# The norm of each attention head: squares summed by two single-pass products, root and reciprocal for logarithm and exponential

### What is the reference?

```python
def rmsnorm(x, g, eps=EPS):
    return x * lax.rsqrt(jnp.mean(x * x, axis=-1, keepdims=True) + eps) * g

def diff_attention(h, w_in, lam, subln_g, w_out, rel_table, lambda_init):
    q, k, v = jnp.split(h @ w_in, 3, axis=-1)      # 8 heads; q and k in two maps of 64 each
    ...
    p = jax.nn.softmax(logits, axis=-1)
    p = p[:, :, 0] - lam_full * p[:, :, 1]
    o = jnp.einsum('bqhk,bkhd->bqhd', p, v)
    o = rmsnorm(o, subln_g, SUBLN_EPS) * (1.0 - lambda_init)
    return o.reshape(B, S, D_MODEL) @ w_out
```

### What does the change do?

The squares are written to PSUM, rounded to float32r by ScalarE (`sq_hi`), and VectorE subtracts to get the rest (`sq_lo`). Two float32r products with a rounded matrix of ones sum them. ScalarE then takes the square root, loads the exponential's table, and VectorE takes the reciprocal. The last piece of the conditioning sum is kept ahead of the new subtraction, and what follows it stands behind.

```diff
         ones = sb("ones", [P, P])
+        ones_r = sb("ones_r", [P, P], F32R)
         big = cursor[0]
...
         o_sq = at("o_sq", [P, S], F32, offset_of["pad_v"])
+        sq_hi = at("sq_hi", [P, S], F32R, offset_of["pad_v"])
+        sq_lo = at("sq_lo", [P, S], F32R, offset_of["rms"])
 
...
         rel_out, rel_back, store = sem("rel_out"), sem("rel_back"), sem("store")
-        ones_ready = sem("ones_ready")
+        ones_ready, ones_rounded = sem("ones_ready"), sem("ones_rounded")
         pool_mean = sem("pool_mean")
...
         pt_hi_done = sem("pt_hi_done")
-        o_copied, o_squared, ms_read, o_inv = sem("o_copied"), sem("o_squared"), sem("ms_read"), sem("o_inv")
+        sq_hi_done, sq_lo_done = sem("sq_hi_done"), sem("sq_lo_done")
+        o_copied, o_squared, ms_read = sem("o_copied"), sem("o_squared"), sem("ms_read")
         pad_ready, silu_done, a_hi_done = sem("pad_ready"), sem("silu_done"), sem("a_hi_done")
...
 
-        EPS5, NEG_LAM, SUB_G, EPS6, LSUM, LEXP, TABLE = 0, 1, 2, 3, 4, 6, 50
+        EPS5, NEG_LAM, SUB_G, EPS6, LSUM, LEXP, TABLE, TABLE_SQRT = 0, 1, 2, 3, 4, 6, 50, 51
         GATE_COL = 40
...
 
-                nc.scalar.activation(sm(TABLE), ones[:, 0:1], function)
+                nc.scalar.activation(sm(TABLE_SQRT if function == ACT.Sqrt else TABLE), ones[:, 0:1], function)
 
...
                 hi_of_h(0, m)
+
+            act.wait_ge(ones_ready, 1)
+            nc.scalar.activation(ones_r[:], ones[:], ACT.Copy).then_inc(ones_rounded, 1)
 
...
                 act.wait_ge(o_normed, lin(it, c + 1, 2))
-                nc.scalar.activation(o_sq[:], psum[:, OB], ACT.Square).then_inc(o_squared, 1)
+                nc.scalar.activation(psum[:, OB], psum[:, OB], ACT.Square).then_inc(o_squared, 1)
+                act.wait_ge(o_squared, lin(it, c + 1, 2))
+                nc.scalar.activation(sq_hi[:], psum[:, OB], ACT.Copy).then_inc(sq_hi_done, 1)
                 if next_qk:
                     copy_v(it, c + 1)
                 for m in range(EARLY if isinstance(it, int) and c == 0 else 0):
                     o_high(m)
-                load_table(ACT.Ln)
+                load_table(ACT.Sqrt)
                 act.wait_ge(ms_done, lin(it, c + 1, 2))
-                nc.scalar.activation(o_sq[:], psum[:, OB], ACT.Ln, bias=sm(EPS5),
+                nc.scalar.activation(o_sq[:], psum[:, OB], ACT.Sqrt, bias=sm(EPS5),
                                      scale=1.0 / (2 * HD)).then_inc(ms_read, 1)
                 act.wait_ge(ms_read, lin(it, c + 2, 2))
-                nc.scalar.activation(o_sq[:], o_sq[:], ACT.Exp, scale=-0.5).then_inc(o_inv, 1)
+                if next_qk:
+                    load_table(ACT.Exp)
 
...
 
+            pe.wait_ge(ones_rounded, 1)
+
             def attention_steps(it, c):
...
                 def mean_square():
-                    pe.wait_ge(o_squared, lin(it, c + 1, 2))
-                    nc.tensor.matmul(psum[:, OB], ones[:], o_sq[:], start=True, stop=True).then_inc(ms_done, 1)
+                    pe.wait_ge(sq_lo_done, lin(it, c + 1, 2))
+                    nc.tensor.matmul(psum[:, OB], ones_r[:], sq_hi[:], start=True, stop=False)
+                    nc.tensor.matmul(psum[:, OB], ones_r[:], sq_lo[:], start=False, stop=True).then_inc(ms_done, 1)
 
...
 
-                def rest_of_ada():
-                    ada(3)
+                def ada_out():
                     dve.wait_ge(ada_mm, lin(it, CH0 + c + 1, 2))
...
                 if not lows:
-                    rest_of_ada()
+                    ada(3)
+                dve.wait_ge(sq_hi_done, lin(it, c + 1, 2))
+                V.tensor_tensor(sq_lo[:], psum[:, OB], f(sq_hi[:]), ALU.subtract).then_inc(sq_lo_done, 1)
+                if not lows:
+                    ada_out()
                 if next_qk:
                     logits(it, c + 1, 0)
                 for m in range(EARLY if isinstance(it, int) and c == 0 else 0):
                     o_low(m)
                 dve.wait_ge(o_copied, lin(it, c + 1, 2))
-                dve.wait_ge(o_inv, lin(it, c + 1, 2))
+                dve.wait_ge(ms_read, lin(it, c + 2, 2))
+                V.reciprocal(o_sq[:], o_sq[:]).then_inc(dve_step, own.tick())
+                dve.wait_ge(dve_step, own.now())
                 o_g = tile_of(o_t, lin(it, c, 2))
                 V.scalar_tensor_tensor(out=o_g, in0=o_g, scalar=sm(SUB_G), in1=o_sq[:],
                                        op0=ALU.mult, op1=ALU.mult).then_inc(o_normed, 1)
                 if lows:
                     o_low(HEADS - 1)
-                    rest_of_ada()
+                    ada(3)
+                    ada_out()
 
             logits(0, 0, 0)
-            own.loop(24)
+            own.loop(26)
             with dve.Fori(0, 3) as it:
```

### What did one profiled run look like?

How to read it: one execution, slowest core, us unless ns; L and a number is a source line. 1 busy time by engine, 2 the same in 40 slices (tenths; PEclk the granted TensorE clock), 3 DMA queues, 4 the chain that set the end, 5 groups by cost and what they waited for, 6 DMA issues and landing times.

```text
span 1263.1 us, 16845 instructions
## 1 busy us (share of the span) xinstructions
PE 1231.2 (97%) x5504; PEld 983.2 (78%) x5504; DVE 706.3 (56%) x1160; ACT 564.0 (45%) x896; POOL 531.3 (42%) x265
## 2 busy tenths in 40 slices
PE   8999999989999999999999999999999999999996
PEld 6877777667888888888888777577888888888884
DVE  5677767753766633346887899972533333340002
ACT  4356566644544334442224665662544444442221
POOL 2333322123443344454442688644344444454440
PEclk7899999999999999999998999999999999999998
DMA  9744443222455532236773222113233332232321
GB/s 360 234 136 146 149 166 116 101 100 67 160 184 189 166 100 99 88 105 226 243 242 100 96 68 67 33 34 100 67 100 100 100 100 91 91 107 93 106 77 66
DMA packets 45639, 157.04 MB, mean 124 GB/s; under 512 B 5536, under 2 KB 5792, under 8 KB 45600
## 3 DMA queue, kind: packets, MB, share of 16 engines
q1 hardware_dynamic: 44928, 156.21, 36.9%
q10 hardware_dynamic: 672, 0.34, 0.1%
HBM read 154.10 MB, written 2.42 MB: 124 GB/s over the span
## 4 chain that ended last, share of the span: by engine, by line
PE 83%; DVE 10%; issue 2%; ACT 2%; DMA 1%; SPq 0%; DVEq 0%; ACTq 0%
PE psum L917 25%; PE psum L918 24%; PE psum L919 24%; DVE psum L1754 3%; PE psum L1245 2%; PE psum L947 2%; PE psum L928 1%; DMA ada_first<-ada_w 1%; DVE psum L1480 1%; DVE pt_lo L1489 1%; PE psum L1074 1%; DVE acc L1331 1%; DVE psum L1355 1%; PE psum L1270 1%; PE psum L1101 1%
## 5 line engine op out<-in xcount | busy, mean ns | idle before, releaser
L502 POOL TENSOR_TENSOR w_lo<-w_raw,w_hi 128x1024 fp32r<-128x1024 f32 (+1 forms) x192 | 456.1, 2391 | 677.1 <-ACT w_hi L589 677.1
L917 PE MATMUL psum<-h_hi,w_hi 128*128 128x512 f32 x1152 | 465.9, 404 | 4.3 <-DVE x L1584 2.2
L919 PE MATMUL psum<-h_hi,w_lo 128*128 128x512 f32 x1152 | 452.0, 392 | 0.0
L918 PE MATMUL psum<-h_lo,w_hi 128*128 128x512 f32 x1152 | 451.8, 392 | 0.0
L917 PEld LDWEIGHTS psum<-h_hi,w_hi 128*128 128x128 f32 x1152 | 219.0, 190 | 54.6 <-issue 7.6
L919 PEld LDWEIGHTS psum<-h_hi,w_lo 128*128 128x128 f32 x1152 | 218.2, 189 | 46.9
L918 PEld LDWEIGHTS psum<-h_lo,w_hi 128*128 128x128 f32 x1152 | 218.9, 190 | 45.5 <-issue 3.4
L589 ACT ACTIVATE w_hi<-w_raw 128x1024 fp32r<-128x1024 f32 (+1 forms) x192 | 195.8, 1032 | 84.7 <-DMA w_raw<-w_tiles 84.6
L917 PE MATMUL psum<-a_hi,w_hi 128*128 128x512 f32 x352 | 137.1, 389 | 0.9 <-issue 0.9
L919 PE MATMUL psum<-a_hi,w_lo 128*128 128x512 f32 x352 | 137.0, 389 | 0.0
L918 PE MATMUL psum<-a_lo,w_hi 128*128 128x512 f32 x352 | 137.0, 389 | 0.0
(11 more groups left out here) (185 smaller groups left out, 1331.6 us busy)
## 6 DMA issues: line engine op xcount, KB each, us to landing
w_raw<-w_tiles SPq DMA_DIRECT2D x160, 512.0 KB, 3.3
ada_buf<-ada_w SPq DMA_DIRECT2D x32, 512.0 KB, 3.3
w_raw<-w_tiles SPq DMA_DIRECT2D x32, 448.0 KB, 3.1
ada_late<-ada_w SPq DMA_DIRECT2D x28, 512.0 KB, 5.3
ada_mid<-ada_w SPq DMA_DIRECT2D x20, 512.0 KB, 4.6
ada_first<-ada_w SPq DMA_DIRECT2D x16, 512.0 KB, 10.0
x<-x_in SPq DMA_DIRECT2D x4, 512.0 KB, 7.0
bias<-rel_scratch SPq DMA_DIRECT2D x8, 256.0 KB, 6.5
```

The lines of the kernel that those rows point to most:

```text
L502: nc.gpsimd.tensor_tensor(w_lo[:, slot, 0:k], w_raw[:, (ph.tile + l) % 2, 0:k], f(w_hi[:, slot, 0:k]), ALU.subtract).then_inc(lo_done, 1)
L917: nc.tensor.matmul(dst, w_hi[:, slot, k], rhs_hi, start=first, stop=False)
L918: nc.tensor.matmul(dst, w_hi[:, slot, k], rhs_lo, start=False, stop=False)
L919: return nc.tensor.matmul(dst, w_lo[:, slot, k], rhs_hi, start=False, stop=last)
```

### What were the times without the change?

| what | value |
|---|---|
| time, median of 3 runs | 1266.55 us (1265.33 to 1268.99) |
| profiled execution: its own time, its span | 1264.87 us, 1263.1 us |
| TensorE (PE) busy | 1231.2 us, 97% of the span |
| VectorE (DVE) busy | 706.3 us, 56% |
| ScalarE (ACT) busy | 564.0 us, 45% |
| GpSimd (POOL) busy | 531.3 us, 42% |
| granted TensorE clock, mean | 0.98 |
| chain that ended last | PE 83%, DVE 10%, issue 2%, ACT 2%, DMA 1% |

### Faster or slower?

New time over old: 1.0117, so slower.

The changed kernel takes 1281.46 us, the median of 4 runs (1276.83 to 1282.77), against 1266.59 us before: 1.0117 times as long, with a 95% interval of 1.0095 to 1.0139. The change makes the kernel slower by about 15 us. These are the top of the changed kernel's page and its chain that ended last; the execution shown here took 1276.83 us.

The account below looks back on a forecast made before the run. TensorE, almost gapless in attention, bounds the kernel, waiting once a head for VectorE's logits. Seven hand-overs cost 15 us, the last head about 2 beyond its 1.2 us stall; stated total 1266.5 + 14.5 = 1281 us, between 1263 and 1290.

Parts of the forecast that it names:

- The reciprocal's length decides: On VectorE, ahead of o_t's scaling and the next logits: about 7 ns an element, an estimated 3.7 us for 512.
- Up to 1.56 us of reciprocal is hidden: VectorE was free at 138.55 and idle 1.56 us until 140.11; a reciprocal up to that length costs nothing.
- A hand-over between heads loses 2.1 us, seven of them 15 us: Between heads, VectorE's logits come 2.1 us later and hold TensorE's score product back as long; 15 us over seven.
- the early gain of TensorE is absorbed by the later wait: In each hand-over, the gain from the cheaper sum vanishes in the score product's wait for VectorE's logits.
- the one that was named: The score product at 144.35, said to wait for VectorE's logits and be held back 2.1 us.
- The last head adds its stall of 1.2 us and about 2 more: Last head: stall of about 1.2 us with less work in between; its scaling, gating the output projection, adds about 2.
- The sum of 14.5 us: Total loss forecast for the whole kernel: about 1266.5 + 14.5 = 1281 us.
- the 3.2 us of saved products: On TensorE, two single-pass products gain 0.4 us a head, 3.2 over eight.
- the 12 us that the prediction gave for a reciprocal of 3.3 us: Alternative total: if the reciprocal takes 3.3 us, the sum of losses is nearer 12.
- The two single-pass products save 0.4 us a head: TensorE's sum of squares in each head: about 0.46 us instead of about 0.86, a gain of 0.4.

### Why was the prediction right?

The prediction was 1281 us, for 14.5 us of loss; the changed kernel took 1281.46, and 1279.62 us in a second comparison. The main cause of the measured outcome is the reciprocal that moves onto VectorE, 3.35 us long and ahead of the logits for which TensorE's next score product waits. With half of it (1.75 us) the kernel took 1267.39 us and with none 1266.85, against 1266.86 before the change.

**The reciprocal's length decides.** Right, and its size was luck. It was put at 3.7 us, about 7 ns an element, from a narrow one (158 ns for 2 elements, against 144 ns for one element of a plain product), and 3.35 us was measured. The 14 ns between those rows are no rate: in the same trace a plain addition of 4 elements takes as long as the reciprocal of 2.

```profile
L1537 DVE TENSOR_TENSOR mod<-psum,prm 128x4 f32 x6 | 1.0, 162 | 9.4 <-PE psum L928 9.4
```

The three lengths measured, 1.75 us for 256 columns, 2.85 for 432 and 3.35 for 512, give 6.25 ns a column, where VectorE's subtraction out of PSUM takes 0.55 us for 384 and 0.69 for 512 columns, about 1.1 ns a column. The page "VectorE: DVE Perf Modes" of the Trainium skill, section "Walkthrough: the 8-slice pipeline in each mode", says that reciprocal divides iteratively with a repeat count of 8. The traces agree that it is slower than one pass: a column costs about 6 times what it does in the subtraction.

**Up to 1.56 us of reciprocal is hidden.** Right in kind. VectorE idled for 1.56 us before its scaling (1.96 us once the sum is split); a reciprocal of 1.75 us cost nothing, one of 3.35 us made a head 1.57 us longer (27.01 against 25.44 us).

**A hand-over between heads loses 2.1 us, seven of them 15 us.** This term was mis-sized. A head became 1.18 us longer in the loop (27.01 against 25.83). Two parts made it less: the reciprocal was 0.35 us shorter than assumed, and the statement that the early gain of TensorE is absorbed by the later wait was wrong. The cheaper sum brings the next head's first logits forward, so the reciprocal begins 3.00 us after the sum, where VectorE had been free only after 3.49. Together they leave about 1.4 us, an estimate; the last 0.2 us were not traced. Also, the product that waits is the score product before the one that was named: the load of its weights shows 1.43 us of idle time, while the later one has its usual pause.

The seventh hand-over, behind the loop, cost more than the others. The step from the seventh to the last head grew by 3.7 us (35.91 against 32.19); with half a reciprocal it was 32.71, so 3.2 us of the growth go with the reciprocal's length. TensorE waited 1.9 us for the logits there, against 0.6 with half a reciprocal, and the granted clock behind the wait was 0.61, where it was 1.00 with half a reciprocal: part of the stretch ran at 1.2 GHz. These are the two stretches, the changed kernel's first (stretch, length, busy us of the five engines, granted clock, DMA share, GB/s):

```profile
257.60:262.00 4.40, 4.22 (x12) 2.96 (x12) 4.33 (x9) 0.90 (x3) 1.95 (x1) 0.61 0.00 0
...
247.40:252.00 4.60, 4.34 (x20) 3.03 (x21) 4.20 (x15) 2.46 (x6) 2.39 (x1) 1.00 0.00 0
```

The prediction had no term for the clock.

**The last head adds its stall of 1.2 us and about 2 more.** The mechanisms are right and both sizes too high. TensorE waited 1.11 us for the subtraction before the last sum and 1.01 us for the last head's scaled output:

```profile
283.32 0.50 PE L1125 MATMUL psum<-sq_hi,ones_r 128*128 128x512 f32 x1 [1.11 <-DVE sq_lo L1554]
...
290.52 0.50 PE L927 MATMUL psum<-h_hi,w_hi 128*128 128x512 f32 x1 [1.01 <-DVE h_lo L1482]
```

With half a reciprocal, where the first of these waits is the same, the step to the last head was only 0.5 us longer than before the change. From the last sum to the first residual the changed kernel took 0.9 us more.

**The sum of 14.5 us.** The terms as the prediction states them, 15, 1.2 and 2, make 18.2; one comes near 14.5 (15.0) only by taking the 3.2 us of saved products off again, which the prediction calls absorbed. Measured, the loop's six hand-overs (7.3 us), the step to the last head (3.7) and the end (0.9) give the 11.9 us that the attention stage grew by, from 198.0 to 209.9 us. That is the 12 us that the prediction gave for a reciprocal of 3.3 us, but the parts differ: smaller hand-overs in the loop, a larger seventh and a smaller last head cancel. The other 2 to 3 us between 11.9 us and the medians' 14 to 15 were not found in the stage. So that the time came within 0.5 us of the forecast is in part luck. The reciprocal's share is firm all the same: between half of it and the whole, with nothing else changed, the stage grew by 13.9 us (196.1 to 209.9) and the median by 14.1 (12.2 with the second measurement of the changed kernel).

**The two single-pass products save 0.4 us a head.** Right for TensorE and without effect on the time. They cost 0.46 us instead of about 0.86, and without the wide reciprocal the stage is 2.0 us shorter than before. Yet the split sum alone took 1267.12 us, with an interval for the ratio of 0.9991 to 1.0027. With it a head of the loop is 0.28 us shorter, and the step to the last head gives that back (34.42 against 32.19 us).

**What the prediction did not see.** The change is two halves that do not add up: the sums alone cost nothing, root and reciprocal alone cost 32 us (1298.46 us), both together 14 to 15. The 0.4 us by which the cheaper sum brings VectorE forward (its reciprocal begins 3.00 us after the sum instead of 3.41) decide whether the scaling of o_t starts 0.2 us before a GpSimd subtraction or 0.2 us after it. After it, the scaling takes 2.69 us instead of 0.75, a head takes 30.6 us, and the granted clock falls to 0.83 in the ten microseconds behind TensorE's 2.93 us of idle time. With the reciprocal cut by 0.5 us in that kernel the scaling was ahead of GpSimd again, and the time fell by 20.6 us, to 1277.84.

### What carries over to other kernels?

Before an operation moves to an engine that is half idle, look up how long that engine idles at this very place and who waits for what comes next: 1.75 us of new work were free here and 3.35 us were not. Price an operation at its full width, since a row with two elements says almost nothing about the rate; here the estimate from it came out near by luck. And when a change has two halves, one may be worth its place only by the 0.4 us that it gives to the other.

### What did the runs show of the hardware?

VectorE and GpSimd can hold each other up until the one that began first is done. A scaling with two operands in SBUF that starts 0.20 us behind a GpSimd subtraction takes 2.69 us instead of 0.75; when it starts 0.18 us ahead, GpSimd's subtraction takes 2.80 us instead of 2.35. The page "SBUF — State Buffer" of the Trainium skill, section "SBUF: two separate sides", states such an exclusive lock, held for the whole instruction by whoever starts first, between GpSimd and VectorE operations with two inputs in SBUF. These traces agree. A VectorE subtraction with one of its operands in PSUM was not held up: in the changed kernel it began while GpSimd's subtraction ran from 145.92 to 148.72 us and took its usual time.

```profile
147.10 0.69 DVE L1520 TENSOR_TENSOR v_lo<-psum,v_hi 128x512 fp32r<-128x512 f32 x1
```

Besides GpSimd's 2.80 us in each head of the loop, the changed kernel has one such block that the kernel before has not, in the step to the last head:

```profile
257.20 2.36 POOL L506 TENSOR_TENSOR w_lo<-w_raw,w_hi 128x1024 fp32r<-128x1024 f32 x1 [21.16 <-ACT w_hi L593]
...
257.83 2.28 DVE L1482 TENSOR_TENSOR h_lo<-o_t,h_hi 128x512 fp32r<-128x512 f32 x1
```

The subtraction of h_lo takes 0.68 us just before, and 2.28 us here, until GpSimd is done. That this block costs time is not shown: TensorE's pause before the next score products is 0.31 us, against 0.22 before the change.

The granted clock fell behind waits of TensorE: to 0.83 in the ten microseconds behind 2.93 us of idle time with root and reciprocal alone, and to 0.61 in the 4.4 us behind the changed kernel's wait of 1.9 us, while it stayed at 1.00 behind the 1.01 us of idle time before the same product in a head of the loop. Whether the wait alone brings it down is not shown.

The reciprocal's 6.25 ns a column is the last point: one call over 512 columns holds VectorE as long as some five subtractions of that width.
